# Three seven-product feed-forwards: order of the first roundings, place of the second silu, place of the eleventh unit

**Profile.** The page is one execution under the profiler, slowest core; times in us unless marked ns, Lnnn a source line. Parts: engine busy times, 40 slices in busy tenths (PEclk is TensorE's granted clock), DMA queues, the critical chain, the costliest instruction groups (busy, mean ns, idle before and its releaser), DMA issues.

```text
span 3835.3 us, 50958 instructions
## 1 busy us (share of the span) xinstructions
PE 3706.9 (97%) x20580; PEld 3118.8 (81%) x20580; DVE 2354.2 (61%) x3602; ACT 1527.1 (40%) x2446; POOL 268.6 (7%) x209
## 2 busy tenths in 40 slices
PE   7999999999999998999999999999999999969999
PEld 4868778888888866788889986899977888748998
DVE  5446566765556446544488877888743444488886
ACT  3245443323234424323354445544432222475443
POOL 0000001860000010000000011000020000200000
PEclk8899999999999989999999999999999999999999
DMA  5200012333322201222233322333322222202332
GB/s 211 96 28 1 1 39 83 132 132 121 131 90 69 72 23 33 83 99 98 89 102 102 105 94 78 93 105 99 105 79 86 94 99 88 78 12 87 107 109 89
DMA packets 233146, 330.38 MB, mean 86 GB/s; under 512 B 14417, under 2 KB 151249, under 8 KB 232913
## 3 DMA queue, kind: packets, MB, share of 16 engines
q1 hardware_dynamic: 230320, 320.40, 25.4%
q10 hardware_dynamic: 2592, 6.74, 0.5%
HBM read 324.99 MB, written 2.10 MB: 85 GB/s over the span
## 4 chain that ended last, share of the span: by engine, by line
PE 85%; DVE 5%; ACT 2%; issue 1%; POOL 0%; ACTq 0%; DVEq 0%
PE ps L837 17%; PE ps L839 17%; PE ps L838 17%; PE ps L1742 5%; PE ps L1744 5%; PE ps L1743 5%; PE ps L2141 2%; PE ps L2126 1%; PE ps L2116 1%; PE ps L2117 1%; PE ps L2021 1%; PE ps L2022 1%; PE ps L2023 1%; DVE t L436 1%; PE ps L3234 1%
## 5 line engine op out<-in xcount | busy, mean ns | idle before, releaser
L837 PE MATMUL ps<-t 128*128 128x512 f32 (+1 forms) x2620 | 958.3, 366 | 4.3 <-DVE t L3636 2.7
L838 PE MATMUL ps<-t 128*128 128x512 f32 (+1 forms) x2620 | 951.3, 363 | 0.0
L839 PE MATMUL ps<-t 128*128 128x512 f32 (+1 forms) x2620 | 950.3, 363 | 0.0
L436 DVE TENSOR_TENSOR t<-t 128x1024 fp32r<-128x1024 f32 (+2 forms) x454 | 536.8, 1184 | 299.3 <-ACT t L423 296.3
L423 ACT ACTIVATE t<-t 128x1024 fp32r<-128x1024 f32 (+2 forms) x454 | 458.4, 1010 | 635.4 <-PE ps L839 419.7
L837 PEld LDWEIGHTS ps<-t 128*128 128x128 f32 x2620 | 499.5, 191 | 87.4 <-issue 6.7
L838 PEld LDWEIGHTS ps<-t 128*128 128x128 f32 x2620 | 499.4, 191 | 76.9 <-issue 1.9
L839 PEld LDWEIGHTS ps<-t 128*128 128x128 f32 x2620 | 498.9, 190 | 77.4
L1742 PE MATMUL ps<-blocks_hi,t 128*128 128x256 f32 x1392 | 393.6, 283 | 17.0 <-DVE t L436 16.6
L1743 PE MATMUL ps<-blocks_lo,t 128*128 128x256 f32 x1392 | 390.9, 281 | 0.0
L1744 PE MATMUL ps<-blocks_hi,t 128*128 128x256 f32 x1392 | 390.8, 281 | 0.0
(11 more groups left out here) (484 smaller groups left out, 5835.5 us busy)
## 6 DMA issues: line engine op xcount, KB each, us to landing
t<-w_up SPq DMA_DIRECT2D x88, 512.0 KB, 3.5
t<-w_ada SPq DMA_DIRECT2D x160, 256.0 KB, 3.1
t<-w_s_up SPq DMA_DIRECT2D x138, 256.0 KB, 3.5
raw_more<-w_s_up SPq DMA_DIRECT2D x126, 256.0 KB, 3.5
t<-w_s_up SPq DMA_DIRECT2D x44, 512.0 KB, 3.3
t<-w_down SPq DMA_DIRECT2D x32, 512.0 KB, 3.5
raw_more<-w_s_down SPq DMA_DIRECT2D x54, 256.0 KB, 2.6
t<-w_s_down SPq DMA_DIRECT2D x42, 256.0 KB, 2.7
```

What stands on the lines that cost most here:

```text
L436: k.V.tensor_tensor(lo, self.slot(self.raw_at[n])[:, 0:self.size(n)], hi.bitcast(F32), ALU.subtract).then_inc(self.lo_done.sem, 1)
L837: k.T.matmul(out, wh, hh, start=(i == 0), stop=False)
L838: k.T.matmul(out, wh, hl, start=False, stop=False)
L839: ins = k.T.matmul(out, wl, hh, start=False, stop=(i == len(kts) - 1))
```

**Old kernel.**

| what | value |
|---|---|
| median time of 3 executions | 3825.49 us (3821.24 to 3825.62) |
| profiled execution: its time | 3836.61 us |
| profiled execution: its span | 3835.3 us |
| TensorE matmuls busy | 3706.9 us, 97% of the span |
| VectorE busy | 2354.2 us, 61% |
| ScalarE busy | 1527.1 us, 40% |
| products of the units, lines 1742 to 1744, streamed weights | 393.6 + 390.9 + 390.8 us |
| TensorE idle right before line 1742 | 17.0 us, 16.6 of it ended by line 436 on VectorE |
| granted TensorE clock, mean of the span | 0.973 of full speed |

**Reference program.**

```python
def swiglu(h, w_gate, w_up, w_down):          # 1024 -> 2816 (gate and up) -> 1024
    return (jax.nn.silu(h @ w_gate) * (h @ w_up)) @ w_down

x = x + 0.5 * swiglu(rmsnorm_2(x, norm), w_gate, w_up, w_down)
```

**Patch.**

`BlockFeed` makes and rounds the first unit's weight tiles in another order: A11, S1 and S2 are rounded by ScalarE during input tiles 6 and 7 right after the roundings of the blocks that go with them; on VectorE the low part of S1 moves from tile 7 to tile 6 (ahead of a low part of an earlier pair of tiles and of an addition of squares, which now comes last), and the low part of S2 moves ahead of the last block's and of the last addition of squares. The sum of the squares on TensorE, its root, its reciprocal and its spread come one product later in the first unit. In every unit, ScalarE's second silu comes ahead of the rounding in the seventh step. Units 9 and 10, side by side before, have two downs of the fourth group between them, and two instead of four follow unit 10 (two, then the eight of the fifth group); the sums S1 and S2 of unit 10 are made during those two downs.

```diff
     return [*ups[0:3], ... ups[7], *downs[2][4:], ups[8],
-            *downs[3][:4], ups[9], ups[10], *downs[3][4:], *downs[4]]
+            *downs[3][:4], ups[9], *downs[3][4:6], ups[10], *downs[3][6:], *downs[4]]
...
 # BlockFeed.act (ScalarE)
-        if m > 5:
-            k.stream.split_hi(self.first + m - 6)
+        if m == 6:
+            k.stream.split_hi(self.first)
...
         elif odd:
             self.act_hi(p, 2)
+            k.stream.split_hi(self.first + 2)
             self.act_hi(p, 1)
             self.act_square(m)
         else:
             if p:
                 self.act_hi(p - 1, 2)
             self.act_hi(p, 0)
+            if m == 6:
+                k.stream.split_hi(self.first + 1)
             self.act_square(m)
...
 # BlockFeed.dve (VectorE)
         if m == 7:
             self.dve_add(6)
-            st.split_lo(self.first + 1)
             self.dve_t234(p)
             st.sum(self.up, 0, "S2")
             self.dve_lo(p, 2)
+            st.split_lo(self.first + 2)
             self.dve_lo(p, 1)
...
         else:
-            if m:
-                self.dve_add(m - 1)
             if m == 6:
                 st.sum(self.up, 0, "S1")
+            elif m:
+                self.dve_add(m - 1)
             self.dve_t1(p)
             if m == 6:
                 st.split_lo(self.first)
             self.dve_lo(p, 0)
+            if m == 6:
+                st.split_lo(self.first + 1)
             if p:
                 self.dve_lo(p - 1, 2)
+            if m == 6:
+                self.dve_add(m - 1)
...
 # seven_ffn: TensorE in unit 0
-                if u == 0 and q == 1:
+                if u == 0 and q == 2:
                     source.pe_columns()
-                if u == 0 and q == 2:
+                if u == 0 and q == 3:
                     source.pe_spread()
...
 # seven_ffn: ScalarE
                     for q in range(7):
-                        if j == 0 and q == 2:
+                        if q == 6:
+                            act_silu(j, 0)
+                        if j == 0 and q == 3:
                             source.act_root()
                         st.split_hi(st.look(c + q))
-                        if j == 0 and q == 3:
+                        if j == 0 and q == 4:
                             source.act_rstd()
...
                         if q == 4:
                             act_silu(j, 1)
-                        if q == 6:
-                            act_silu(j, 0)
...
 # seven_ffn: VectorE
-                        if j == 0 and q == 2:
+                        if j == 0 and q == 3:
                             source.dve_diagonal()
...
-                    ahead = steps[n + 4 - m % 4][0:2] if j < 3 or j == 3 and m < 4 else ("down", 0)
-                    if ahead[0] == "up" and m % 4 == 1:
-                        st.sum(up, ahead[1], "S1")
+                    due = {(s[0], n + i) for i, s in enumerate(steps[n:n + 4])}
+                    if ("up", n + 3) in due and m % 4 == 1 or ("up", n + 2) in due and m % 4 == 0 and j == 3:
+                        st.sum(up, steps[n + (3 if m % 4 == 1 else 2)][1], "S1")
                     st.split_lo(c + 2 if j < 4 else st.look(c))
-                    if ahead[0] == "up" and m % 4 == 2:
-                        st.sum(up, ahead[1], "S2")
+                    if ("up", n + 2) in due and m % 4 == 2 or ("up", n + 1) in due and m % 4 == 1:
+                        st.sum(up, steps[n + (2 if m % 4 == 2 else 1)][1], "S2")
```

More of the change, by code:

```diff
@@ L92, in seven_order @@
     return [*ups[0:3], *downs[0][:4], ups[3], *downs[0][4:], ups[4], *downs[1][:4], ups[5], *downs[1][4:], ups[6],
-            *downs[2][:4], ups[7], *downs[2][4:], ups[8], *downs[3][:4], ups[9], ups[10], *downs[3][4:], *downs[4]]
+            *downs[2][:4], ups[7], *downs[2][4:], ups[8], *downs[3][:4], ups[9], *downs[3][4:6], ups[10], *downs[3][6:], *downs[4]]
 def split_plan():
```

**Effect.** About level: a run takes 0.22% less time than it did.

Timed in turn on the same chip, 20 executions each, the kernel took 3821.74 us (median; 3813.03 to 3829.90) after the change and 3830.15 us (3821.24 to 3837.68) before it. The ratio is 0.9978 with a 95% interval of 0.9971 to 0.9984: faster by 8.4 us, between 6.1 and 11.1 us. The base itself moved: its first three executions had a median of 3825.49 us.

A forecast was written before the change was run, and what follows sets the result against it. TensorE was taken to bound the kernel, standing still at the changed places only for VectorE's low parts. Savings of 6.3 + 3.7 + 3 = 13 us gave 3812.5 us, between 3803 and 3821.

The forecast's parts named there:

- the mechanism where units meet: Where units meet: VectorE stands 1.05 us for the second silu, delaying TensorE's low part; silu ahead of rounding returns it.
- the head's term: Start of each stage: S3 (1.14 us) leaves the chain to S2's low part; 1.0 us a head, 3 us in all.
- Six places where units 0, 1 and 2 meet: Two places per stage: the silu ahead of the rounding gives back 1.05 us at each, 6.3 us in all.
- Units 9 and 10: Where units 9 and 10 meet, once per stage: two downs hide the whole wait; three places, 3.7 us.
- The granted clock: In the head's 61 us: clock of 0.97, about 1.8 us lost, may return with shorter idle; none counted.
- The feared waits of 2 to 3 us a stage: Delayed last input tile and two too-short downs open new waits beyond the gain; about 3834 us; slower given 0.06.

**Why the prediction was partly right.**

The forecast was 13 us less, 3812.5 us, between 3803 and 3821; measured were 3821.74 us and a gain of 8.4 us (6.1 to 11.1). The direction and the mechanism where units meet held; the head's term failed, and the time lies 0.7 us above the range.

- **Main cause of the measured gain: the silu.** With each unit's second silu alone moved ahead of ScalarE's seventh rounding, the old kernel took 0.9978 of its time, the same ratio as the whole change, and its three stages lost 11.1 us, as many as with the whole change (about 10 us of it where units meet, the rest by a higher granted clock in the first unit of the first stage). ScalarE had stood with the silu behind a rounding whose input VectorE had not made yet; VectorE in turn stood 1.05 us for the silu, and TensorE for a weight tile's low part (what the rounding leaves over), two VectorE instructions later. The Trainium skill's page "TensorE: Matmul & The Clock Gate" (section "Architectural detail: the array is 16× 32×32, not 1× 128×128") states that ScalarE and VectorE take their instructions strictly first in, first out. The traces agree: with the silu put ahead, the 1.05 us are gone with no other instruction changed.
- **Six places where units 0, 1 and 2 meet, forecast 6.3 us:** right. With the silu alone they gave 2.3, 2.3 and 2.0 us in the three stages, 6.6 us; in the changed kernel they gave about 6 us.
- **Units 9 and 10, forecast 3.7 us for the two downs:** right in size, wrong as a share. The downs alone took out 1.41 to 1.44 us a stage, 4.3 us. But the silu alone takes 1.16 us of that wait as well; added to the silu with the old head, the downs shortened the second stage from 343.50 to 343.24 us. What the change would give without the silu was not run.
- **The head, forecast 1.0 us a stage, 3 us in all: the step that failed.** The head is the start of a stage, where its first unit's input and first weight tiles are made. The sum followed VectorE's chain to the low part of S2, the weights of the unit's third product, and that did end sooner (7.3 us after the second stage's first matmul in place of 9.1). But it took this gain for TensorE's, and two things stood in between. The third product needs the first one's bank empty, and ScalarE's copy out of it, behind the rounding of A12 (the fourth product's weights) as before, ended 8.5 us after the first matmul (7.9 before): now it ended last, and the third product began only 0.56 us sooner. And TensorE's sum of the squares, 1.02 us that had lain inside the old wait, was moved behind that product, where nothing hid it. TensorE waited 2.78 us in one piece, where the old head had 2.3 us in two, and unit 0 took 26.10 us in place of 25.79; in the first stage it waited 5.4 us, where the old head had 3.9. With the head alone put back, the stages changed by −0.56, +0.15 and +0.10 us; in the first stage, where the matmuls' pace was alike, the new head cost 0.56 us. With the copy put ahead of that rounding instead, unit 0 fell to 25.15 us in the third stage (26.09 with the change), so the copy's place is shown to cost the head about 1 us there; the shift of the squares is read from the traces and was not run alone. Part of the cost in unit 1 probably is the norm's factor, one product later: VectorE stood 1.11 us for it and then had no pause up to the low part that TensorE waited for in unit 1. Of the wait where units 0 and 1 meet 0.55 us stayed, against 0.13 us with the old head.
- **The granted clock, no gain counted:** right. Unit 0 has a granted clock of 0.93 before and after in the second stage; after one wait of 2.8 us as after the two shorter ones, a stretch of 16 or 17 matmuls follows at the lower of the two clocks, 1.2 in place of 2.4 GHz, with starts 0.21 us apart in place of 0.12. The wait's length alone does not settle it: with the copy put first, unit 0 had a clock of 1.00 in the second stage and of 0.93 in the third, both behind a wait of 1.8 us.
- **The feared waits of 2 to 3 us a stage** did not come in the downs, but one of that length did stand at the head of the second and third stage, and one of 5.4 us at that of the first; they took the place of old waits of 2.3 and 3.9 us.
- **The number.** Of the distance from 3812.5 to 3821.74 us, 4.7 us are the base, which was 3825.49 us in three executions and 3830.15 us in twenty; 4.6 us are the gain, 8.4 in place of 13. Without the head's 3 us the sum would have been 10 us, inside the measured interval; the stages of the trace show 11.1. A range of 18 us left little for a base known from three executions, when 20 executions spread over 16 us: with the gain as measured, the base of three would have ended inside it.

**What to carry to other kernels.**

In engines that work through a queue in order, look at what stands ahead of a small instruction on the critical chain: one silu behind a rounding that was not ready cost nine waits, and moving it alone gave as much as the whole change. When a chain is reordered, follow every engine that feeds it: of the 1.9 us that VectorE's low part gained at the head, ScalarE's copy out of a bank, which ended in time before, let only 0.56 us through. Look also at the work that a wait hides: the sum of the squares cost nothing inside the old wait and about 1 us behind it. And when two changes each take out the same wait, price them one at a time.

**What was not expected of the hardware.**

The same stream of 256-column matmuls runs at two paces at the same granted clock of 1.00: one every 118 ns or one every 113 ns. Where it changes in the changed kernel, it does so at the start of a unit's third product. TensorE's timeline of the changed kernel, second stage, about the third product of unit 10 (start in us first):

```profile
2731.16 0.28 PE L1749 MATMUL ps<-blocks_hi,t 128*128 128x256 f32 x1
2731.28 0.28 PE L1750 MATMUL ps<-blocks_lo,t 128*128 128x256 f32 x1
2731.40 0.28 PE L1751 MATMUL ps<-blocks_hi,t 128*128 128x256 f32 x1
2731.51 0.37 PE L1749 MATMUL ps<-blocks_hi,t 128*128 128x256 f32 x1
2731.72 0.28 PE L1750 MATMUL ps<-blocks_lo,t 128*128 128x256 f32 x1
2731.83 0.28 PE L1751 MATMUL ps<-blocks_hi,t 128*128 128x256 f32 x1
2731.95 0.28 PE L1749 MATMUL ps<-blocks_hi,t 128*128 128x256 f32 x1
```

The starts lie 0.12, 0.12 and 0.11 us apart up to the third product, and behind it 0.11 and 0.12: 118 ns and then 113 ns in the mean over a product. In the second and third stage of the changed kernel the faster pace also set in at unit 1's third product, behind a wait of 0.55 us, and ended at unit 2's third, behind one of 0.56 us. Over the last five products of unit 10, and of unit 1, this is worth 0.5 us each: about 0.4 of one of the waits that the change was about. The kernel before had the faster pace in the third stage alone, from unit 1's third product to unit 2's; the changed kernel had it in unit 10 of all three stages; the changed kernel with the copy of the first product put ahead of the rounding of A12 kept it in unit 10 of the first stage alone. What decides it was not tested.
